# A gated attention block on eight cores: the index total moved to another PSUM bank, two dense weight slots put around the turning of the second outputs, and the closing scaling and stores shared by two engines

## The chip, the cores and the metric

The kernel runs as one program on all 8 cores of one Trainium2 chip. The metric is the device time in microseconds of the slowest core. Three runs of the kernel before took 472.08, 472.76 and 474.96 us; the median is 472.76 us.

## The reference

The input is a sequence of 512 tokens of width 2048, in float32, one layer.

```
u = rms_norm(x, norm_gain)
q_sb,k_sb,v_sb,z_sb, q_sa,k_sa,v_sa,z_sa, q_ix,k_ix,w_ix, g_sb,g_sa = split(u @ w_in)
o_sb = stick_breaking_attention(q_sb, k_sb, v_sb)             # 8 heads of 128
o_sa = indexed_sparse_attention(q_sa, k_sa, v_sa, q_ix, k_ix, w_ix)  # top 128 keys by index score
y_sb = (o_sb * silu(z_sb)) @ w_branch_sb
y_sa = (o_sa * silu(z_sa)) @ w_branch_sa
h    = x + (sigmoid(g_sb) * y_sb + sigmoid(g_sa) * y_sa) @ w_out
out  = rms_norm(h, final_norm_gain)
```

The index score of a query and a key is a sum over 16 index heads of a weighted relu of a dot product. The 128 best visible keys of each query are picked by it, and the softmax of the second branch runs over these alone.

## The kernel before

**Work per core.** Each core owns 64 of the 512 queries and computes everything for them. It normalises all 512 tokens itself. No core talks to another. Each core therefore streams all the weights once: 136 slots of 1 MB and one of 640 KB. A slot is 128 partitions by 2048 float32 values; it holds two row blocks of 1024 columns.

**The stream.** The list `STREAM` gives one fixed order of slots. SP issues one load for each slot in that order (L283 to L299). The slots lie in a ring of 11 buffers (`raw`), and late in the kernel 2 more (`late`) join it. From then on SP waits until TensorE has used slot n - 13 before it issues the load of slot n (L294). TensorE counts used slots in the semaphore `slot_used`, always in the order of the stream. Each matmul group in turn waits for its own slot to land (`arrived`).

**TensorE's order.** It is written out by hand. Dense slots (projections by `dense`, 8 matmuls of 512 columns each) are put between the attention steps so that ScalarE's evictions are hidden behind them. The stages are: turning the tokens; the first query projection and the index keys; eight score steps for `k_sb`; the projection `q_sa` with the index dots; the index total; eight score steps for `k_sa`; then twice eight weighted steps with `v_sb` and with `v_sa`; the four branch projections; the output projection; the closing norm.

**The index total (L946 to L949).** After the last of eight partial sums on VectorE (`index_score`) TensorE folds two halves of the partitions into one by a matmul into `STEP[0]`. VectorE adds the mask (`masked_score`, L677) and then starts on picking keys. `STEP[0]` and `STEP[1]` are also the banks into which the first weights are turned (`turn_weights(0, 0)` and `(1, 0)`). So TensorE waits for `pick_step`, the masked score, before it turns them. Next it turns `q_sa` into the bank `TURN`.

**The weighted steps with `v_sa` (k = 1).** In each step s TensorE runs `weighted_steps(s, 1)`, then the dense slots of `WITH_V[1][s]`, then `output_step(2s)` and `(2s + 1)`, which use slot `v_sa` s. `WITH_V[1]` deals 9 dense slots over 8 steps: one in each, and two in step 3. What is left, `y_sb1` slot 3, comes behind the loop. Then `turn_outputs(1)` turns the gathered outputs, VectorE multiplies them by the gate (`outputs(1)`, L715), and the projection `y_sa0` may start, since it reads `o_sa`. VectorE runs `gated_sb(1)` (L721) ahead of `outputs(1)`; it needs `y_sb1` to be finished.

**The tail.** The eight slots of each half of the output projection end the stream: `out0` 0 to 3, `out1` 0 to 3, `out0` 4 to 7, `out1` 4 to 7. The projection `out1` closes it. Then come the residual, the squares on ScalarE, a small matmul that sums them, and one chain of 1-column operations on VectorE and ScalarE for the root. VectorE scales both halves of the result by two factors (L812), and SP stores each half (L302) and waits for both stores. POOL loads the final gain (2 x 256 KB) once `v_sa` slot 7 has been used (L327 to L330).

Of the kernel before, what the change touches and what calls it, by code (L numbers as in the profile page):

```python
# [18 lines left out]
BANK = 512  # L19
# [20 lines left out]
STREAM = [("x", kt) for kt in range(QT)] + [("q_sb", 0), ("kix", 0)] + [("q_sb", s) for s in range(1, 8)]  # L40


def dealt(keys, counts):
    out, n = [], 0
    for c in counts:
        out.append(keys[n:n + c])
        n += c
    assert n == len(keys)
    return out
# [10 lines left out]
for k in range(2):  # L60
# [3 lines left out]
    if k == 0:  # L64
# [1 line left out]
STREAM += [("g2", 2), ("g2", 3)]  # L66

WITH_V = (dealt([("g2", s) for s in range(4, 8)] + [("g3", s) for s in range(6)], [1, 1, 1, 1, 1, 1, 2, 2]),
          dealt([("g3", 6), ("g3", 7)] + [("y_sb0", s) for s in range(4)] + [("y_sb1", s) for s in range(3)],
                [1, 1, 1, 2, 1, 1, 1, 1]))  # L70
for k in range(2):
    for s in range(8):
        STREAM += WITH_V[k][s] + [(("v_sb", "v_sa")[k], s)]
STREAM.append(("y_sb1", 3))
STREAM += [(f"y_sa{c}", s) for c in range(2) for s in range(4)]
STREAM += [(f"out{c}", s) for half in range(2) for c in range(2) for s in range(4 * half, 4 * half + 4)]
AT = {k: n for n, k in enumerate([k for k in STREAM if k[0] != "x"])}
# [19 lines left out]
def build():  # L97
    nc = bass.Bass("TRN2", target_bir_lowering=False, dynamic_dma_scratch_size=1024)
# [111 lines left out]
    def sem(name):  # L210
        return nc.alloc_semaphore(name)
# [28 lines left out]
    sig_ready, y_free, mix_step = sem("sig_ready"), sem("y_free"), sem("mix_step")  # L240
    mix_turned, mix_ready = sem("mix_turned"), sem("mix_ready")
    h_ready, hg_ready, fin_sq = sem("h_ready"), sem("hg_ready"), sem("fin_sq")
    fin_total, fin_step, fin_rooted, y_ready = sem("fin_total"), sem("fin_step"), sem("fin_rooted"), sem("y_ready")

    def used(eng, key):
        eng.wait_ge(slot_used, AT[key] + 1)
# [32 lines left out]
    with block:  # L279

        @block.sync
        def _(sp):
            sp.dma_start(xres[:, :, :].rearrange("p c n -> p (c n)"), x_res).then_inc(xres_loaded, 16)  # L283
            for stage, s in STREAM:
                if stage == "x":
                    sp.dma_start(xs[:, s, :], x_all[s]).then_inc(x_loaded[s], 16)
                    continue
                n = AT[stage, s]
                if RAW_RING <= n < WIDER:
                    sp.wait_ge(slot_used, n - RAW_RING + 1)  # L290
                elif WIDER <= n < WIDER + LATE:
                    sp.wait_ge(z_step, 2 * KT)
                elif n >= WIDER + LATE:
                    sp.wait_ge(slot_used, n - RAW_RING - LATE + 1)  # L294
                if stage == "kix":
                    dst, src = slot(n)[:, 0:KIXW], w_kix
                else:
                    dst, src = slot(n), weights[WSLOT[stage, s]]
                sp.dma_start(dst, src).then_inc(slot_loaded[SLOT_OF[n]], 16)  # L299
            for c in range(2):  # L300
                sp.wait_ge(y_ready, c + 1)
                sp.dma_start(y[:, BANK * c:BANK * c + BANK], hg[:, c, :]).then_inc(y_stored, 16)  # L302
            sp.wait_ge(y_stored, 32)

        @block.gpsimd
# [27 lines left out]
        def _(act):  # L333
# [227 lines left out]
            square_h(1)  # L561
            act.wait_ge(fin_step, 1)
            A(root[:, FIN_COL:FIN_COL + 1], var[:, FIN_COL:FIN_COL + 1], ACT.Sqrt).then_inc(fin_rooted, 1)

        @block.vector
        def _(dve):
# [5 lines left out]
            def reciprocal_root(col, step, first):  # L572
                v_, r_, t_, y_ = (a[:, col:col + 1] for a in (var, root, tmp, inv))
                V.reciprocal(y_, r_).then_inc(step, 1)
                dve.wait_ge(step, first + 2)
                V.tensor_scalar(t_, v_, y_, y_, ALU.mult, ALU.mult).then_inc(step, 1)
                dve.wait_ge(step, first + 3)
                V.tensor_scalar(t_, t_, -0.5, 1.5, ALU.mult, ALU.add).then_inc(step, 1)
                dve.wait_ge(step, first + 4)
                if col != FIN_COL:  # L580
                    V.tensor_tensor(rstd[:, col:col + 1], y_, t_, ALU.mult).then_inc(step, 1)
# [94 lines left out]

            def masked_score():  # L677
                dve.wait_ge(score_done, 1)
                V.tensor_tensor(score[own_rows, :], STEP[0][own_rows, :], visible[own_rows, :], ALU.add
                                ).then_inc(pick_step, 1)  # L680

            def find_top(r):
# [29 lines left out]
            def outputs(k):  # L712
                dve.wait_ge(o_turned, k + 1)
                dve.wait_ge(turn_free, TURNS[("z_sb", "z_sa")[k]] + 1)
                V.tensor_tensor((o_sb, o_sa)[k][:, :, :].rearrange("p h q -> p (h q)"), O_TURNED[:, :], silu[:, k, :],  # L715
                                ALU.mult).then_inc(o_ready, 1)

            def gated_sb(half):
                used(dve, (f"y_sb{half}", 3))
                dve.wait_ge(sig_ready, 1)  # L720
                V.tensor_tensor(mixed[:, half, :], unit_bank(f"y_sb{half}"), sig[:, half, :], ALU.mult).then_inc(y_free, 1)  # L721
# [74 lines left out]
                turned_weights(kt, 1)  # L796
            outputs(0)
            gated_sb(0)
            gated_sb(1)
            outputs(1)  # L800
            gated_sa(0)
            gated_sa(1)
            residual(0)
# [2 lines left out]
            variance(FIN_COL, TOTAL[:, 0:1], fin_step)  # L806
            dve.wait_ge(fin_rooted, 1)
            reciprocal_root(FIN_COL, fin_step, 0)
            dve.wait_ge(hg_ready, 2)
            for c in range(2):  # L810
                t = hg[:, c, :]
                V.tensor_scalar(t, t, inv[:, FIN_COL:FIN_COL + 1], tmp[:, FIN_COL:FIN_COL + 1], ALU.mult,  # L812
                                ALU.mult).then_inc(y_ready, 1)

        @block.tensor
        def _(pe):
# [16 lines left out]
            def dense(unit, s):  # L833
                if unit.startswith("out"):
                    tokens, slots = mix, 8
                    if s % 4 == 0:
                        pe.wait_ge(mix_ready, s // 4 + 1)
                else:
                    tokens, slots = (o_sb, 4) if unit.startswith("y_sb") else (o_sa, 4) if unit.startswith("y_sa") else (ut, 8)
                    if s == 0:  # L840
                        unit_free(unit)
                x = arrived(pe, (unit, s))
                for j in range(2):
                    t = 2 * s + j
                    a = t if tokens is not mix else 8 * (t // 8) + 2 * (t % 4) + t // 4 % 2
                    for b in range(2):
                        m = mm(unit_bank(unit)[OWN * b:OWN * b + OWN, :], tokens[:, a, :],
                               x[:, UNIT * j + BANK * b:UNIT * j + BANK * b + BANK], start=t == 0, stop=t == 2 * slots - 1)
                m.then_inc(slot_used, 1)

            def turn(unit):
                if TURNS[unit]:
                    pe.wait_ge(turn_free, TURNS[unit])
                pe.wait_ge(unit_out, AT_UNIT[unit] + 1)
                for g in range(4):
                    m = nc.tensor.transpose(TURN[:, P * g:P * g + P], sums[:, AT_UNIT[unit] % 2, P * g:P * g + P], ident[:, :])  # L856
                m.then_inc(turn_done, 1)
# [40 lines left out]
            def turn_weights(kt, k):  # L898
                t = QT * k + kt
                if kt >= 2 - k:  # L900
                    pe.wait_ge(a_ready, t - 1 + k)
                p = (p_sb, p_sa)[k]
                for i in range(kt, QT):
                    m = nc.tensor.transpose(turned_bank(kt, k)[:, P * (i - kt):P * (i - kt) + P],  # L904
                                            of_tile(p, i)[:, P * kt:P * kt + P], ident[:, :])
                m.then_inc(a_turned, 1)
# [38 lines left out]

            def index_total():  # L946
                pe.wait_ge(relu_used, PAIRS)
                nc.tensor.matmul(STEP[0][own_cols, :], fold[:, 0, :], acc[:, :], start=True, stop=True
                                 ).then_inc(score_done, 1)  # L949

            def weighted_steps(s, k):
# [38 lines left out]
            def turn_outputs(k):  # L990
                pe.wait_ge(o_out, k + 1)
                if k == 0:
                    pe.wait_ge(a_ready, 2 * QT)
                else:
                    pe.wait_ge(o_ready, 1)
                for e in range(HEADS // 2):
                    m = nc.tensor.transpose(O_TURNED[:, P * e:P * e + P], o_sums[:, P * e:P * e + P], ident[:, :])
                m.then_inc(o_turned, 1)
# [82 lines left out]
                dense("q_sa", s)  # L1081
            index_total()
            pe.wait_ge(sb_w, 3)
            pe.wait_ge(pick_step, 1)
            turn_weights(0, 0)
            turn_weights(1, 0)
            turn("q_sa")
            scores("k_sa")
            pe.wait_ge(pick_ready, 1)
# [7 lines left out]
            for k in range(2):  # L1097
                for s in range(8):
# [8 lines left out]
                    if k == 1 and s == 0:  # L1107
                        turn_outputs(0)

            dense("y_sb1", 3)  # L1110
            turn_outputs(1)
            for s in range(4):
                dense("y_sa0", s)
            for s in range(4):
# [74 lines left out]
```

## Time and profile before

| what | value |
|---|---|
| median of 3 runs | 472.76 us |
| the profiled execution's own time | 470.29 us |
| span of its slowest core, 5 | 468.7 us |
| spans of the other cores | 464.6 to 467.5 us |
| TensorE busy | 435.1 us (93%) |
| ScalarE busy | 115.5 us (25%) |
| VectorE busy | 80.2 us (17%) |
| weight queue, share of 16 DMA engines | 93.9%, 148.51 MB |
| mean granted clock of TensorE, core 5 | 0.989 |

Busy shares are over the whole span. The weight queue's share is the time its packets took, out of 16 engines for the whole span. Both the matrix engine and the DMA engines are busy for over nine tenths of the span, so what counts is which of the two sets the end, stage by stage. Times inside a trace are microseconds from the first instruction of the core; the profile is of core 5 if no other is named.

### The profile page before, as it was taken

The page shows a single profiled execution, that of the slowest core. Times are in us where ns is not written, and L with a number is a line of the kernel's source. Part 1 is how long each engine was busy: PE and PEld are TensorE (multiplying, and loading weights), DVE is VectorE, ACT ScalarE, POOL GpSimd, SP SyncE. Part 2 cuts the span into 40 slices and gives each one's busy share as a digit, 9 for nine tenths or more (in the row PEclk, how much of TensorE's full clock was granted, in tenths as well). Part 3 has the DMA queues.
Part 4 walks back from the last instruction along what each step waited for, and adds up shares of the span by engine and source line. Part 5 has one row for each costly group of instructions (what it writes and reads, how often), then busy time and mean ns, then how long its engine had stood idle before and what let it go on. Part 6 is the DMA issues. An engine that isn't in the chain of part 4 may idle for free.

```text
span 468.7 us, 6556 instructions; the slowest of 8 cores (464.6 to 468.7 us)
## 1 busy us (share of the span) xinstructions
PE 435.1 (93%) x2536; PEld 245.7 (52%) x2536; DVE 80.2 (17%) x158; ACT 115.5 (25%) x187; POOL 5.7 (1%) x16
## 2 busy tenths in 40 slices
PE   1579999999999998999999998999999999989973
PEld 1554345545555433555555556777768777733311
DVE  1660100000000275882101011010000000021012
ACT  3721141222222642322323204221121212102000
POOL 3000000000000000000000000000000000000000
PEclk9989999999999999999999999999999999999997
DMA  7999999999999999999999999998898999899971
GB/s 220 326 345 341 349 344 346 316 336 338 346 350 339 347 342 317 336 346 344 345 348 348 331 327 336 343 345 294 294 318 301 299 304 295 270 310 349 345 278 48
DMA packets 21214, 149.47 MB, mean 319 GB/s; under 512 B 2624, under 2 KB 2624, under 8 KB 3264
## 3 DMA queue, kind: packets, MB, share of 16 engines
q1 hardware_dynamic: 20736, 148.51, 93.9%
q0 software_dynamic: 160, 0.52, 0.4%
q8 instruction: 21, 0.34, 0.3%
q14 instruction: 9, 0.07, 0.1%
q10 hardware_dynamic: 288, 0.01, 0.0%
HBM read 148.51 MB, written 0.52 MB: 318 GB/s over the span
## 4 chain that ended last, share of the span: by engine, by line
PE 83%; DMA 6%; ACT 4%; DVE 3%; issue 3%; DVEq 0%; ACTq 0%; SPq 0%
PE banks L818 76%; DMA raw<-weights 5%; PE banks L887 3%; DMA xres<-x_res 1%; PE banks L868 1%; ACT junk_x L340 1%; PE banks L904 1%; PE banks L856 1%; DVE xs L592 1%; PE banks L1010 0%; ACT p_sa L448 0%; DVE acc L672 0%; ACT L535 0%; ACT L511 0%; ACT p_sb L410 0%
## 5 line engine op out<-in xcount | busy, mean ns | idle before, releaser
L818 PE MATMUL banks<-raw,ut 128*64 128x512 f32 (+1 forms) x600 | 133.1, 579 | 0.0
L818 PEld LDWEIGHTS banks<-raw,ut 128*64 128x64 f32 x600 | 39.4, 137 | 65.5 <-issue 64.0
L818 PE MATMUL banks<-xt,qp 128*128 128x512 f32 (+3 forms) x256 | 73.5, 440 | 0.0
L818 PEld LDWEIGHTS banks<-xt,qp 128*128 128x128 f32 x256 | 42.2, 190 | 31.6 <-issue 22.3
L456 ACT ACTIVATE au<-banks,gain 128x512 f32<-128x512 f32 x32 | 21.6, 687 | 98.0 <-PE banks L818 97.7
L374 ACT ACTIVATE qp<-banks,gain 128x512 f32<-128x512 f32 x32 | 20.3, 684 | 64.2 <-PE banks L887 64.2
L386 ACT ACTIVATE mapped<-banks 128x512 f32<-128x512 f32 x32 | 19.1, 598 | 55.2 <-PE banks L818 55.2
L818 PEld LDWEIGHTS banks<-raw,au 128*64 128x64 f32 x448 | 25.4, 137 | 9.8 <-issue 9.8
L818 PE MATMUL banks<-raw,q 128*64 128x256 f32 x256 | 30.3, 379 | 0.0
L818 PE MATMUL banks<-raw,mix 128*64 128x512 f32 x112 | 26.8, 627 | 3.2 <-DMA raw<-weights 3.2
L818 PE MATMUL banks<-raw,au 128*64 128x128 f32 x448 | 27.1, 273 | 1.4 <-ACT au L456 0.9
L818 PEld LDWEIGHTS banks<-raw,q 128*64 128x64 f32 x256 | 18.4, 137 | 16.1 <-issue 9.1
L868 PE MATMUL banks<-ident,xs 128*128 128x128 f32 x64 | 11.9, 369 | 10.1 <-DVE xs L592 10.1
L818 PEld LDWEIGHTS banks<-raw,mix 128*64 128x64 f32 x112 | 8.3, 142 | 20.7 <-issue 20.7
L887 PE MATMUL banks<-ident,mapped 128*128 128x128 f32 x128 | 16.7, 273 | 0.0
L868 PEld LDWEIGHTS banks<-ident,xs 128*128 128x128 f32 x64 | 10.9, 196 | 10.8 <-issue 10.8
L887 PEld LDWEIGHTS banks<-ident,mapped 128*128 128x128 f32 x128 | 14.8, 140 | 3.0 <-issue 1.6
L818 PE MATMUL banks<-a_sa_hi,xn_hi 128*128 128x512 f32 (+1 forms) x32 | 12.5, 390 | 0.0
L818 PE MATMUL banks<-raw,o_sa 128*64 128x512 f32 x56 | 12.4, 594 | 0.0
L818 PE MATMUL banks<-a_sb_hi,xn_hi 128*128 128x512 f32 (+1 forms) x32 | 12.4, 388 | 0.0
L818 PE MATMUL banks<-a_sa_hi,xn_lo 128*128 128x512 f32 (+1 forms) x32 | 11.8, 369 | 0.0
L818 PE MATMUL banks<-a_sb_hi,xn_lo 128*128 128x512 f32 (+1 forms) x32 | 11.8, 369 | 0.0
(157 smaller groups left out, 340.9 us busy)
## 6 DMA issues: line engine op xcount, KB each, us to landing
raw<-weights SPq DMA_DIRECT2D x128, 1024.0 KB, 23.5
late<-weights SPq DMA_DIRECT2D x8, 1024.0 KB, 11.0
xs<-x_all SPq DMA_DIRECT2D x4, 1024.0 KB, 12.7
raw<-w_kix SPq DMA_DIRECT2D x1, 640.0 KB, 19.9
xres<-x_res SPq DMA_DIRECT2D x1, 512.0 KB, 5.8
fgain<-fgain_in POOLq DMA_DIRECT2D x2, 256.0 KB, 11.0
y<-hg SPq DMA_DIRECT2D x2, 256.0 KB, 2.4
gain<-gain_in ACTq DMA_DIRECT2D x1, 8.0 KB, 6.0
```

What stands on the lines that cost most here:

```text
L340: A(junk_x[:, :], xs[:, kt, :], ACT.Square, accum_out=ss[:, kt:kt + 1]).then_inc(squared, 1)
L374: A(rows_of(qp[:, d % 2, :]), by_query(STEP[d % 2][:, :]), ACT.Copy, scale=gain[:, d:d + 1]).then_inc(qp_ready, 1)
L386: A(mapped[:, half, :, :, :], STEP[half][:, :].rearrange("p (a j d) -> p a j d", a=2, j=2), ACT.Copy).then_inc(mapped_ready, 1)
L456: A(au[:, d % 2, :, :], by_head(STEP[d % 2][:, :]), ACT.Copy, scale=gain[:, d:d + 1]).then_inc(au_ready, 1)
L592: V.tensor_scalar(x, x, rstd[:, kt:kt + 1], None, ALU.mult).then_inc(xs_ready, 1)
L818: return nc.tensor.matmul(out, a, b, start=start, stop=stop, skip_group_check=True)
L856: m = nc.tensor.transpose(TURN[:, P * g:P * g + P], sums[:, AT_UNIT[unit] % 2, P * g:P * g + P], ident[:, :])
L868: m = nc.tensor.transpose(bank[3 + b][:, P * t:P * t + P], xs[:, kt, P * d:P * d + P], ident[:, :])
L887: m = nc.tensor.transpose(STEP[j][:, P * pair:P * pair + P], mapped[:, pair // 2, pair % 2, j, :], ident[:, :])
L904: m = nc.tensor.transpose(turned_bank(kt, k)[:, P * (i - kt):P * (i - kt) + P], of_tile(p, i)[:, P * kt:P * kt + P], ident[:, :])
```

## The change

1. `index_total` writes the bank `TURN` instead of `STEP[0]`, and `masked_score` reads it there. TensorE's wait for `pick_step` moves from before `turn_weights(0, 0)` to behind `turn_weights(1, 0)`, before `turn("q_sa")`.
2. `WITH_V[1]` deals 8 dense slots, one to each step. Behind the loop TensorE runs `y_sb1` slot 2, then `turn_outputs(1)`, then `y_sb1` slot 3. The stream's order follows. VectorE runs `outputs(1)` ahead of `gated_sb(1)`.
3. In the closing, VectorE forms the product of the two factors (one 1-column operation more), ScalarE scales the left half by it and issues its store itself, and VectorE scales the right half as before and SP stores it.

```diff
 WITH_V = (dealt([("g2", s) for s in range(4, 8)] + [("g3", s) for s in range(6)], [1, 1, 1, 1, 1, 1, 2, 2]),
-          dealt([("g3", 6), ("g3", 7)] + [("y_sb0", s) for s in range(4)] + [("y_sb1", s) for s in range(3)],
-                [1, 1, 1, 2, 1, 1, 1, 1]))
+          dealt([("g3", 6), ("g3", 7)] + [("y_sb0", s) for s in range(4)] + [("y_sb1", s) for s in range(2)], [1] * 8))
...
-STREAM.append(("y_sb1", 3))
+STREAM += [("y_sb1", 2), ("y_sb1", 3)]
...
-            for c in range(2):
-                sp.wait_ge(y_ready, c + 1)
-                sp.dma_start(y[:, BANK * c:BANK * c + BANK], hg[:, c, :]).then_inc(y_stored, 16)
+            sp.wait_ge(y_right_ready, 1)
+            sp.dma_start(y[:, BANK:2 * BANK], hg[:, 1, :]).then_inc(y_stored, 16)
...
             A(root[:, FIN_COL:FIN_COL + 1], var[:, FIN_COL:FIN_COL + 1], ACT.Sqrt).then_inc(fin_rooted, 1)
+            act.wait_ge(fin_scale, 1)
+            act.wait_ge(hg_ready, 1)
+            A(hg[:, 0, :], hg[:, 0, :], ACT.Copy, scale=rstd[:, FIN_COL:FIN_COL + 1]).then_inc(y_left_ready, 1)
+            act.wait_ge(y_left_ready, 1)
+            act.dma_start(y[:, 0:BANK], hg[:, 0, :]).then_inc(y_stored, 16)
...
-                V.tensor_tensor(score[own_rows, :], STEP[0][own_rows, :], visible[own_rows, :], ALU.add
+                V.tensor_tensor(score[own_rows, :], TURN[own_rows, :], visible[own_rows, :], ALU.add
...
             gated_sb(0)
+            outputs(1)
             gated_sb(1)
-            outputs(1)
...
+            fin = slice(FIN_COL, FIN_COL + 1)
+            V.tensor_tensor(rstd[:, fin], inv[:, fin], tmp[:, fin], ALU.mult).then_inc(fin_scale, 1)
             dve.wait_ge(hg_ready, 2)
-            for c in range(2):
-                t = hg[:, c, :]
-                V.tensor_scalar(t, t, inv[:, FIN_COL:FIN_COL + 1], tmp[:, FIN_COL:FIN_COL + 1], ALU.mult,
-                                ALU.mult).then_inc(y_ready, 1)
+            V.tensor_scalar(hg[:, 1, :], hg[:, 1, :], inv[:, fin], tmp[:, fin], ALU.mult, ALU.mult).then_inc(y_right_ready, 1)
...
-                nc.tensor.matmul(STEP[0][own_cols, :], fold[:, 0, :], acc[:, :], start=True, stop=True
+                nc.tensor.matmul(TURN[own_cols, :], fold[:, 0, :], acc[:, :], start=True, stop=True
...
             index_total()
             pe.wait_ge(sb_w, 3)
-            pe.wait_ge(pick_step, 1)
             turn_weights(0, 0)
             turn_weights(1, 0)
+            pe.wait_ge(pick_step, 1)
             turn("q_sa")
...
+            dense("y_sb1", 2)
+            turn_outputs(1)
             dense("y_sb1", 3)
-            turn_outputs(1)
             for s in range(4):
                 dense("y_sa0", s)
```

## Rows read from the trace of the kernel before

**Rows 1.** Spans and granted clock of the two dies.

```profile
die 0 (median of its cores): 465.5 us, clock 0.993
die 1 (median of its cores): 466.4 us, clock 0.990
```

**Rows 2.** TensorE's waits: waited for, us in total, times, longest us.

```profile
PE banks L818 <- DMA raw<-weights: 3.2, 2, 3.0
PE banks L818 <- DVE o_sa L715: 1.3, 1, 1.3
```

**Rows 3.** Stretches: busy of each engine, PEclk, DMA share, GB/s.

```profile
354.00:411.00 57.00, 57.00 (x442) 41.79 (x440) 1.72 (x3) 10.71 (x16) 1.18 (x2) 1.00 0.89 294
420.00:433.00 13.00, 12.91 (x64) 4.54 (x62) 2.37 (x4) 2.30 (x3) 0.00 (x0) 1.00 1.01 346
408.00:410.00 2.00, 2.00 (x22) 1.02 (x18) 0.00 (x0) 0.60 (x1) 0.59 (x1) 1.00 0.53 139
```

**Rows 4.** The chain of waits near the end: start us, us, what.

```profile
428.96 24.57 DMA raw<-weights
...
453.67 7.18 PE banks L818 x24
```

**Rows 5.** Timeline around the index total: start us, us, engine, what.

```profile
179.76 1.04 PE L948 MATMUL banks<-acc,fold 128*64 128x512 f32 x2 [0.34 <-DVE acc L672]
180.91 0.68 DVE L679 TENSOR_TENSOR score<-banks,visible 64x512 f32<-64x512 f32 x1 [1.30 <-PE banks L948]
181.74 0.96 PE L904 MATMUL banks<-ident,p_sb 128*128 128x128 f32 x7 [0.94 <-DVE score L679]
```

**Rows 6.** Timeline of SP's issues: three successive loads and the last one.

```profile
401.26 0.33 SPq L299 DMA_DIRECT2D raw<-weights  x1
407.10 0.33 SPq L299 DMA_DIRECT2D raw<-weights  x1
408.84 0.33 SPq L299 DMA_DIRECT2D raw<-weights  x1
433.14 0.33 SPq L299 DMA_DIRECT2D raw<-weights  x1
```

**Rows 7.** The loads issued at 407.10, 408.84 and 433.14: us to landing.

```profile
raw<-weights SPq DMA_DIRECT2D x1, 1024.0 KB, 7.7
raw<-weights SPq DMA_DIRECT2D x1, 1024.0 KB, 12.2
raw<-weights SPq DMA_DIRECT2D x1, 1024.0 KB, 25.3
```

**Rows 8.** Timeline around the second outputs' turning.

```profile
410.40 0.66 PE L997 MATMUL banks<-ident,o_sums 128*128 128x128 f32 x4
411.27 0.68 DVE L715 TENSOR_TENSOR o_sa<-banks,silu 128x512 f32<-128x512 f32 x1
```

**Rows 9.** Stretches at the last slots, as Rows 3.

```profile
450.70:453.60 2.90, 0.00 (x0) 0.00 (x0) 0.00 (x0) 0.00 (x0) 0.00 (x0) 1.00 0.93 328
456.20:459.20 3.00, 3.00 (x10) 1.06 (x12) 0.00 (x0) 0.00 (x0) 0.00 (x0) 0.65 0.03 14
```

**Rows 10.** Timeline of the closing, core 5.

```profile
461.72 0.63 ACT L471 ACTIVATE junk_h<-h 128x512 f32<-128x512 f32 x1 [11.46 <-DVE h L735]
464.48 0.15 DVE L578 TENSOR_SCALAR tmp<-tmp 128x1 f32<-128x1 f32 x1
464.81 1.00 DVE L812 TENSOR_SCALAR hg<-hg,inv,tmp 128x512 f32<-128x512 f32 x2 [0.18 <-DVE tmp L578]
465.43 0.34 SPq L302 DMA_DIRECT2D y<-hg  x1
465.89 0.72 SPq L302 DMA_DIRECT2D y<-hg  x1
```

**Rows 11.** The second store's us to landing, and ScalarE's own load.

```profile
y<-hg SPq DMA_DIRECT2D x1, 256.0 KB, 2.5
gain<-gain_in ACTq DMA_DIRECT2D x1, 8.0 KB, 6.0
```

More of the change, by code:

```diff
@@ L242, in build @@
     h_ready, hg_ready, fin_sq = sem("h_ready"), sem("hg_ready"), sem("fin_sq")
-    fin_total, fin_step, fin_rooted, y_ready = sem("fin_total"), sem("fin_step"), sem("fin_rooted"), sem("y_ready")
+    y_left_ready, y_right_ready = sem("y_left_ready"), sem("y_right_ready")
+    fin_total, fin_step, fin_rooted, fin_scale = sem("fin_total"), sem("fin_step"), sem("fin_rooted"), sem("fin_scale")
     def used(eng, key):
```

## The prediction

> **What bounds the kernel now.** I read the spans first. The profiled execution took 470.29 us, its slowest core 468.7; the dies agree within 1 us, at 0.990 and 0.993 of the full clock [rows 1], so neither is disturbed. TensorE's waits come next. Two of them are what the change aims at: 0.9 us for the masked score [rows 5] and 1.3 us for `o_sa` [rows 2]. A third, 3.2 us in two waits for weights [rows 2], is the one to look at. Then the chain of waits near the end [rows 4]. It does not run through TensorE between 428.96 and 453.53: it runs through one load, issued at 428.96 and 24.57 us on its way, and three slots of matmuls follow it. So in the tail the kernel hangs on its loads, not on its matmuls.
>
> The stretches tell when that begins [rows 3]. From 354 to 411 TensorE is busy without a gap and the DMA engines only 0.89 of the time: there a load waits for TensorE to release a buffer. In 420 to 433 the DMA share is 1.01. The last real pause of the DMA engines lies at 408 to 410 (share 0.53). It ends with the load issued at 407.10 [rows 6], that of `out0` slot 2: a buffer is released, the load goes out, and some 2 us later bytes move. From there the queue only grows: the load issued at 407.10 lands after 7.7 us, the next after 12.2, the last, issued at 433.14, after 25.3 [rows 7].
>
> So the last landing, 433.14 + 25.3 = 458.4, is not set by when the last load is issued. It is set by when the queue was last empty and how many slots were then still to come. The price of a slot in a full queue: from the landing of the load of 408.84 (421.0) to 458.4 there are 12 slots, 3.12 us each; at the 346 GB/s of 420 to 433 a slot of 1.05 MB is 3.03 us. I take 3.1. TensorE's own slot in the output projection is shorter, about 1.75 us (the issues of 407.10 and 408.84, one dense slot's or one output step's work apart [rows 6]), so TensorE catches up with any load that lands and waits.
>
> **The index total.** TensorE ends it at 180.80 and starts the turning of weights at 181.74, after 0.94 us [rows 5]. In the new order it goes on at once; the 7 turnings last 0.96 us and end near 181.8. The masked score is ready at 180.91 + 0.68 = 181.59 and the moved wait, ahead of the turning of `q_sa`, finds it done, by a margin of 0.2 us. Queued behind that wait are the turning of `q_sa` and all of the `k_sa` scores. VectorE's mask keeps its time, and its low halves of the turned weights, behind it, wait for ScalarE, which starts 0.9 earlier. Gain: 0.9 us, at all of TensorE's times from there to 407, since no other wait for weights stands in rows 2 before the end. Bounds: 0 (the score ends up behind the turnings) to 0.94.
>
> **The dense slots.** TensorE does the same matmuls. The 1.3 us before `y_sa0` go [rows 2]: TensorE starts the turning at 410.40, and `o_sa` is ready at 411.27 + 0.68 = 411.95 [rows 8], because `gated_sb(1)` ran ahead of it. Now it comes first, and `y_sb1` slot 3 (1.75) lies behind the turning (0.66) and covers it. `y_sb1` slot 2 covers ScalarE's copy of the outputs (128 by 512, like the 0.63 us square of rows 10). So TensorE reaches `y_sa0` 1.4 us earlier (those 1.3 and the small gap ahead of the turning), 2.3 with the index total. Cover in step 3: it keeps one dense slot between the weighted step and its outputs, like its neighbours, none of which has a wait of note. `gated_sb(1)` comes later, and only `y_sa1` needs it, four slots on.
>
> But the releases of buffers move as well, and SP's loads hang on them, 13 slots on. Before, step 3 releases three buffers and each later step two, 1.74 apart and then 5.84 apart (401.26 to 407.10 [rows 6]). Now one of these comes a step later. In the order of the stream, every second load from there on is issued 5.84 - 1.74 = 4.1 us later, and the others at the same time as before. The load of `out0` slot 1, before at 401.26, goes out at 407.10 - 1.75 = 405.35. That of slot 2 stays at 407.10 and that of slot 3 at 408.84. The pause of the DMA engines then ends with slot 1, at 405.35, with one more slot to come than before: 15 instead of 14. The last landing moves by 3.1 - 1.75 = +1.35 us. With the index total's 0.9 taken off each issue: +0.45. TensorE's own 1.4 us behind the loop make the loads of `out1` 1 and later go out earlier, into a queue that is full: worth nothing. They come back as a longer wait for weights, 3.2 + 2.3 + 0.45 = about 6 us in rows 2's first line.
>
> **The closing.** The product (one column, 0.15 us like the operation in front of it [rows 10]) starts at 464.81 in place of the first scaling. ScalarE starts at about 465.1 after two waits, takes 0.63 (its square of the same shape) to 0.72, and issues at 465.9. The store needs 2.5 us [rows 11]: 468.35, against 465.89 + 2.5 = 468.38 now. The right half is issued near 465.6 and lands at 468.0. Gain 0.1 us. Bounds: gain 0.46, the distance of SP's two issues (465.43 and 465.89 [rows 10]); loss 3.5, if ScalarE's store took the 6.0 us of its only load of the kind [rows 11], which ran beside other loads at the start. I take 0.1, by the stores, the nearest rows. The Trainium skill (DMA: Bandwidth & Descriptors, "Issuing engines are not separate DMA queues") says that sharing DMAs between issuing engines saves only issue time, as all run on the same 16 engines; by that the closing could give 0.46 at most, and rows 10 give the issue as 0.72 us.
>
> **The sum.** -0.9 + 1.35 - 0.1 = +0.35 us. The profiled execution would go from 470.29 to 470.6. It lies 2.47 under the median of the runs, and I put the change on the median: 472.76 + 0.35 = 473.1 us. About 1% (4.7 us) is what a measurement of this kernel can tell from no change.
>
> **Rivals.**
> A, the queue is no bound (0.08): TensorE's 2.3 us arrive at the end with the closing's 0.1: 470.3. It needs the 12 last slots in 37.4 - 2.3 = 35.1 us, 2.9 each or some 358 GB/s, where rows 3 show 346 at a share of 1.01. Against it is the chain of rows 4.
> B, the later requests cost nothing, and the index total arrives (0.22): a lone load is mostly latency (7.7 us for 3.1 us of transfer [rows 7]), and the share 0.53 at 408 to 410 says the pause is ragged; the engines may take up the slot early. -0.9 - 0.1: 471.8.
> C, slower, the clock at the last slots (0.15): on core 5 TensorE stood still from 450.70 to 453.60 at clock 1.00, and in 456.2 to 459.2 had 0.65, a mix of its levels 2.4 and 1.2 GHz [rows 9]; the three slots at the end took 7.18 us [rows 4] in place of 5.25. With 6 us of waits instead of 3.2, the low level may lie over the last slot of the slowest core. That slot then takes 3.5 instead of 1.75, nothing hides it, and with the +0.35 it is 472.76 + 2.1 = 474.9. It decides once the granted clock is under 1.00 in the last 2 us before the residual. The Trainium skill (TensorE: Matmul & The Clock Gate, "HAM oscillation — how this bites in real kernels") says that where a slot's matmuls are shorter than the wait for its weights, the engine is throttled anew; the trace agrees on core 5, whose clock fell behind such a wait.
> D, slower, the index total's gain doesn't come (0.08): if the masked score ends behind the turnings, the wait only moves, and the +1.35 stands alone: 474.0.
>
> **How the numbers follow.** The forecast has 0.47: 473.1, its own range 472.0 to 474.2. The range over the cases is 470.4 to 475.6: it takes in B, C and D and most of A, and 0.7 beyond C for the spread of three runs (2.9 us). Faster by over 1% (under 468.0) is beyond even A with all bounds: 0.03. Slower by over 1% (over 477.5) needs C together with a slow store: 0.04. Within 1%: 0.93.
>
> **What would show it.** TensorE's wait for the score gone, the one for `o_sa` gone, the one for weights near 6 us on core 5 (some 5 on the others). The load of `out0` slot 1 issued 1.75 us before that of slot 2, and the DMA engines' last pause ahead of it. The last landing 0.2 to 0.8 us later, though TensorE starts `y_sa0` 2.3 earlier. Two stores, the later one ScalarE's. I am wrong if the last landing comes earlier by 0.5 or more (A or B), or if TensorE still waits between 300 and 400.

## The result and the profile after

The changed kernel took 475.07 us in the median of 22 runs, against 472.85 us for the kernel before in 22 runs. A few executions in both series lie between 497 and 502 us, where one die runs at a lower clock; they are left out of every ratio here, and without them the medians are 474.49 and 472.54 us. The ratio is 1.0044, with a 95% interval of 1.0029 to 1.0058: 2.1 us slower (1.4 to 2.7). The forecast was 473.1 us, +0.35. The sign held. The size did not: 475.07 lies inside the range over all cases (470.4 to 475.6), but outside the forecast's own (472.0 to 474.2).

The excess is not spread evenly. In the order in which the runs are listed, the changed kernel's first eleven have a median of 473.89 us and its last eight one of 475.6. The kernel before shows no such step (472.76 for its first eleven, 472.0 for its last six). The split was found in the numbers afterwards and has no known cause; it leaves open how much of the 2.1 us is the change's own price.

TensorE's waits on core 4, the slowest, from 420 us to the end (waited for, us in total, times, longest):

```profile
PE banks L821 <- DMA raw<-weights: 7.1, 6, 1.7
PE banks L821 <- ACT junk_h L470: 1.8, 1, 1.8
```

The wait for `o_sa` of [rows 2] is gone and so is the one for the score as a line of its own. In its place stand 7.1 us for weights in six waits. A further 1.5 us for weights lies ahead of 185 us, in a stage that the change does not touch. The chain of waits at the end (start us, us, what):

```profile
431.76 1.89 PE banks L821 x8
...
433.72 28.80 DMA raw<-weights
462.52 0.14 issue
462.65 1.95 PE banks L821 x8
```

In [rows 4] a load of 24.57 us ended in front of three slots of matmuls. Now the very last load hangs from 433.72 to 462.52, and one slot follows. TensorE no longer has any part in the end but those 1.95 us.

SP's issues of `out0` slots 0, 1, 2 and 3, to be compared with [rows 6] (where 401.26, 407.10 and 408.84 are slots 1, 2 and 3):

```profile
401.46 0.33 SPq L299 DMA_DIRECT2D raw<-weights  x1
...
407.30 0.33 SPq L299 DMA_DIRECT2D raw<-weights  x1
...
409.04 0.33 SPq L299 DMA_DIRECT2D raw<-weights  x1
...
410.76 0.33 SPq L299 DMA_DIRECT2D raw<-weights  x1
```

Slots 1, 2 and 3 now go out in the pattern in which slots 2, 3 and the next one went out before, behind the long gap of 5.84 us. Counted from the last matmul of `q_sa` slot 7, in the mean of eight cores, slot 1 goes out at 225.8 us, where slot 2 was the first behind that gap before, at 227.7. The stretches around them, columns as in [rows 3]:

```profile
404.00:406.00 2.00, 2.00 (x13) 1.39 (x13) 0.00 (x0) 1.16 (x2) 0.00 (x0) 1.00 1.07 410
408.00:410.00 2.00, 2.00 (x24) 1.22 (x22) 0.00 (x0) 0.60 (x1) 0.40 (x1) 1.00 0.44 66
...
425.00:455.00 30.00, 25.70 (x120) 8.41 (x118) 2.77 (x4) 2.60 (x4) 0.00 (x0) 1.00 1.00 337
```

The last pause of the DMA engines stands between the same times of the trace as before (share 0.44 at 408 to 410, 0.53 in [rows 3]; this execution runs some 1.5 us late by then), but it is ended by the load of slot 1, with 15 slots to come, not 14. That is the step the forecast rested on.

Two things make this trace a poor partner for the one of before. This execution reached the end of `q_sa` 2.1 us later (181.3 against 179.2 us, mean of eight cores), in a stretch that both kernels share line for line, with 1.1 us of waits for weights there in the mean, where the trace of before has none. And its spans are 4.4 us longer in the mean, twice what the timed runs say. So the account below starts at the end of `q_sa`, just ahead of the first changed line, and the timed ratios of each chip have the last word. The kernel before was traced once, so every difference between traces rests on that one execution. Two kernels below, e3 and e7, leave its stream of loads as it is and were traced on other chips; their last landings agree with it within 0.1 us.

### The profile page after: what moved, and what is told of

Its sections match the earlier page's. It is cut to its first block, busy times and chain, and to the rows that moved or that the text cites. A ratio compares the mean times of both kernels' runs of the same rounds, so it can differ in the third digit from the quotient of the medians.

```text
span 472.6 us, 6559 instructions; the slowest of 8 cores (468.0 to 472.6 us)
## 1 busy us (share of the span) xinstructions
PE 432.5 (92%) x2536; PEld 243.0 (51%) x2536; DVE 80.1 (17%) x158; ACT 116.4 (25%) x188; POOL 5.7 (1%) x16
## 4 chain that ended last, share of the span: by engine, by line
PE 75%; DMA 15%; ACT 4%; DVE 3%; issue 3%; DVEq 0%; SPq 0%; ACTq 0%
PE banks L821 69%; DMA raw<-weights 13%; PE banks L890 2%; DMA xs<-x_all 2%; ACT junk_x L339 1%; PE banks L871 1%; PE banks L907 1%; PE banks L859 1%; DVE xs L596 1%; ACT p_sa L447 0%; DVE xt L601 0%; DVE acc L676 0%; ACT L534 0%; ACT L510 0%; ACT p_sb L409 0%
## 5 line engine op out<-in xcount | busy, mean ns | idle before, releaser
L871 PE MATMUL banks<-ident,xs 128*128 128x128 f32 x64 | 9.3, 311 | 11.5 <-DVE xs L596 11.5
L871 PEld LDWEIGHTS banks<-ident,xs 128*128 128x128 f32 x64 | 8.7, 164 | 12.0 <-issue 12.0
```

The lines of the kernel that those rows point to most:

```text
L871: m = nc.tensor.transpose(bank[3 + b][:, P * t:P * t + P], xs[:, kt, P * d:P * d + P], ident[:, :])
```

## The experiments

The kernels of one group ran on one chip beside the kernel before: e1 to e4 (kernel before near 469.2 us), e5 to e8 (near 470.0), e9 to e11 (near 473.6), and e12 (near 469.1). Q is the theory that the queue of loads sets the end, W that TensorE's own time does. The table gives the ratio to the kernel before, and from the traces, as means over eight cores, the time from the last matmul of `q_sa` slot 7 to the last landing, TensorE's waits for weights from 425 us on, and the time from the last slot's last matmul to the end of the span.

| kernel | ratio, 95% interval | to last landing | waits | closing |
|---|---|---|---|---|
| before | 1 | 277.07 | 2.3 | 7.84 |
| e1 index total | 0.9991 (0.9976 to 1.0005) | 276.43 | 2.5 | 7.98 |
| e2 slots | 1.0019 (1.0006 to 1.0032) | 278.47 | 4.8 | 7.85 |
| e3 closing | too few runs for an interval | 277.17 | 2.5 | 8.08 |
| e4 ten slots in the loop | 0.9991 (0.9978 to 1.0005) | 276.01 | 0.05 | 7.80 |
| e5 early final gain | 0.9956 (0.9941 to 0.9971) | 275.50 | 1.2 | 7.93 |
| e6 whole change | 1.0021 (1.0002 to 1.0041) | 278.00 | 4.8 | 8.09 |
| e7 TensorE held up | too few runs for an interval | 277.06 | 1.5 | 8.01 |
| e8 e1, swap, early gain | 0.9941 (0.9902 to 0.9979) | 274.62 | 0.9 | 7.95 |
| e9 two buffers | 0.9961 (0.9945 to 0.9978) | 277.23 | 2.6 | 7.85 |
| e10 e8 and two buffers | 0.994 (0.9919 to 0.9962) | 275.87 | 1.4 | 8.01 |
| e11 change, gain, buffers | 0.9937 (0.9916 to 0.9958) | 276.67 | 2.6 | 8.00 |
| e12 whole change | 1.0021 (1.0009 to 1.0033) | 277.87 | 4.8 | 8.03 |
| the first trace of the change | 1.0044 (1.0029 to 1.0058) | 279.19 | 5.6 | 8.14 |

In the traces of e9 to e11 and in the first trace of the change TensorE waits 0.4 to 1.1 us for weights ahead of 185 us, in all others 0.25 us or less. Their landings are not to be compared with the first row.

**e1_index: the index total alone.** Its diff is part 1 of the change.

> Part 1 of the change alone: the index total in the turning bank, the wait for the masked score behind the first two turnings. Theory Q (the queue of loads sets the end: the last pause of the DMA engines, near 408 us, and the slots still to come, and between 0 and 300 us the queue is never empty): TensorE's wait of 0.9 us goes, but in the trace of the changed kernel TensorE waits for weights at g0 slots 4 and 7, 10 to 25 us behind the index total (0.9 and 0.7 us on core 0), so most of it comes back there: -0.3 us, between -0.9 and 0. Rival W (TensorE's own time sets all of it up to 408 us, as predicted): -0.9 us.

TensorE's time from the end of `q_sa` slot 7 to the end of slot `k_sa` 0 falls from 9.65 to 9.11 us, so the gain is 0.54 us, not 0.94. It is not lost behind, as theory Q had it here: from there to `g2` slot 2 the two kernels agree (88.4 and 88.5 us), with no wait for weights in between on any core. The last landing comes 0.64 us earlier; the timed runs say -0.4 us (-1.1 to +0.2), which by itself is no clear gain. Where the other 0.4 us stayed is seen in the timeline of TensorE and VectorE in the changed kernel, core 4 (start us, us, engine, what, idle before and its end):

```profile
182.24 1.04 PE L951 MATMUL banks<-acc,fold 128*64 128x512 f32 x2 [0.35 <-DVE acc L676]
183.21 0.98 PE L907 MATMUL banks<-ident,p_sb 128*128 128x128 f32 x7
184.43 0.63 PE L859 MATMUL banks<-ident,sums 128*128 128x128 f32 x4 [0.23 <-issue]
...
183.38 0.68 DVE L683 TENSOR_TENSOR score<-banks,visible 64x512 f32<-64x512 f32 x1 [1.30 <-PE banks L951]
```

The turnings do start at once. The score is ready at 184.06 and the turnings end at 184.19, but the turning of `q_sa` starts at 184.43, 0.23 us behind them. In the kernel before it started while the last weights were still being turned (they end at 182.70 on core 5, [rows 5]):

```profile
182.53 0.60 PE L856 MATMUL banks<-ident,sums 128*128 128x128 f32 x4
```

In the mean of eight cores it started 0.16 us ahead of their end, and with the moved wait it starts 0.23 to 0.25 us behind it, in every trace that has the moved wait: that is the missing 0.4 us. The trace also shows what fills it. TensorE passes the moved wait (L1089) at 184.11. Behind it stand the two waits of `turn("q_sa")` itself (L856, L857). What they wait for is there, but they are taken one after the other, at 184.21 and 184.32, and only then come the weights of the turning, at 184.40. In the kernel before these two waits passed at 181.8 and 181.9, while the turnings ran.

**e2_slots: the dense slots alone.** Part 2 of the change.

> Part 2 alone: eight dense slots in the loop, two around the second outputs' turning. Theory Q: the load of out0 slot 1 goes out 4.1 us later and the last pause ends with one slot more to come: +1.35 us, up to +2 with slots at 3.15 us and a ragged pause. Rival W (TensorE's time sets the end): -1.4 us. Rival B of the prediction (later requests cost nothing): 0.

+0.9 us timed (+0.3 to +1.5), +1.40 us at the last landing, +0.8 us in span (467.05 against 466.25 in the mean, with 0.57 us less ahead of `q_sa`'s end). TensorE reaches `y_sa0` 1.3 us earlier, and its waits for weights at the end double to 4.8 us: the 1.3 us turned into waiting, and the later landings came on top. W, which had -1.4 us, is out.

**e3_closing: the closing alone.** Part 3 of the change.

> Part 3 alone: ScalarE scales and stores the left half. By the prediction's step: -0.1 us. Rival: ScalarE's store is slow, +0.3 to +1 us (the changed kernel's page shows it landing after 2.7 us, SP's after 2.5). If parts 1 to 3 do not add up to the whole (+2.1 us), they interact.

From the last slot's last matmul to the end e3 takes 8.08 us in the mean of its cores. Over the nine traces with the old closing that time lies between 7.80 and 8.01, 7.91 in the mean; over the five with the new one between 8.00 and 8.14, 8.07 in the mean. So the closing costs about 0.15 us. The timeline of the changed kernel's core 4:

```profile
468.25 0.15 DVE L582 TENSOR_SCALAR tmp<-tmp 128x1 f32<-128x1 f32 x1
468.51 0.16 DVE L814 TENSOR_TENSOR rstd<-inv,tmp 128x1 f32<-128x1 f32 x1
468.82 0.72 ACT L565 ACTIVATE hg<-hg,rstd 128x512 f32<-128x512 f32 x1 [1.32 <-DVE rstd L814]
468.97 0.55 DVE L816 TENSOR_SCALAR hg<-hg,inv,tmp 128x512 f32<-128x512 f32 x1 [0.30 <-issue]
469.59 0.35 SPq L301 DMA_DIRECT2D y<-hg  x1
469.62 0.37 ACTq L567 DMA_DIRECT2D y<-hg  x1
```

The last factor ends at 468.40. The two stores go out 1.19 and 1.22 us behind it, together. In [rows 10] the factor ended at 464.63 and SP issued 0.80 and 1.26 us behind it. So the later store gains 0.04 us, and the earlier one comes 0.4 us later, since VectorE scales its half only 0.30 us after the product. Issued together, the later one lands 2.7 to 2.8 us after its issue (means of eight cores, five traces), one behind the other 2.5 to 2.7 (nine traces). SP's store of the pair takes 2.54 us, where SP's first store took 2.37, so both are slower together. ScalarE's takes 0.2 us more than SP's beside it; whether that is the company or the engine that issues it, no run tells apart. e3 has too few runs for its ratio to show 0.15 us; the figure rests on the traces alone.

**e4_ten: the opposite of part 2.**

```diff
-          dealt([("g3", 6), ("g3", 7)] + ... + [("y_sb1", s) for s in range(3)], [1, 1, 1, 2, 1, 1, 1, 1]))
+          dealt([("g3", 6), ("g3", 7)] + ... + [("y_sb1", s) for s in range(4)], [1, 1, 1, 2, 1, 1, 2, 1]))
...
-STREAM.append(("y_sb1", 3))
...
-            dense("y_sb1", 3)
             turn_outputs(1)
```

> The opposite of part 2, on the kernel before: all ten dense slots inside the loop (two in steps 3 and 6), none behind it, so TensorE stands bare for ScalarE's copy of the outputs, the turning and the gate (1 us more than before). Theory Q: one more slot is released ahead of the last pause, so one slot fewer is to come: -1.35 us although TensorE waits more. Rival W: +1 us, by TensorE's longer wait behind the loop.

The last landing comes 1.06 us earlier, although TensorE has two waits behind the loop with nothing to cover them. These are its waits from 405 us on, on the slowest core:

```profile
PE banks L817 <- ACT junk_h L470: 1.8, 1, 1.8
PE banks L817 <- DVE o_sa L714: 1.2, 1, 1.2
PE banks L996 <- ACT o_sums L461: 1.0, 1, 1.0
```

No wait for weights is left, and the chain runs through TensorE alone:

```profile
433.75 0.59 PE banks L1002 x4
434.33 22.47 PE banks L817 x104
```

104 matmuls in 22.47 us are 216 ns each, without a gap. So the queue gave 1.06 us, and TensorE now sets the end: its last slot ends 0.84 us earlier, counted as the landings are. The mean span is 1.0 us shorter; the timed runs say -0.4 us (-1.0 to +0.2) and don't settle how much arrives. With e2 the rule holds in both directions: a slot moved behind the last pause costs 1.4 us at the last landing, a slot moved ahead of it gives 1.1.

**e7_hold: TensorE held up, the stream untouched.**

```diff
-                for e in range(HEADS // 2):
+                for e in [e for again in range(4 if k else 1) for e in range(HEADS // 2)]:
                     m = nc.tensor.transpose(O_TURNED[...], o_sums[...], ident[:, :])
```

> The kernel before, with the turning of the second outputs done four times over (12 more matmuls of 128 columns, the same values): TensorE reaches y_sa0 1.8 us later, the stream of loads keeps its order. Theory Q: TensorE's time behind the loop is worth nothing as long as it stays under the 2.2 us of its waits for weights at the end: 0, at most +0.4, and the waits at the end shrink to 0.4 us. Rival W: +1.8 us.

TensorE's turning grows on the chain of the slowest core, and the last load ends the wait all the same:

```profile
411.37 1.92 PE banks L997 x16
...
435.30 23.17 DMA raw<-weights
458.47 0.14 issue
458.60 1.95 PE banks L818 x8
```

From the end of `v_sa` slot 7 to the end of the first slot of `y_sa0` TensorE needs 6.8 us in place of 5.5, and the last landing stays (277.06 against 277.07 us). The waits for weights shrink from 2.3 to 1.5 us. Its spans are 0.1 us longer in the mean, and the two of its runs that a ratio can use took 469.5 and 469.9 us, beside 470.0 for the kernel before. TensorE's time behind the loop is worth nothing as long as its waits for weights can take it up; this is the clearest of the runs against W, which had +1.8.

**e5_fgain: half a slot's bytes out of the full queue.**

```diff
+    fgain = at("fgain", [2, BANK], F, at_sb)
...
-            used(pool, ("v_sa", 7))
+            used(pool, ("v_sb", 7))
```

> The kernel before, with the final gain (2 x 256 KB) loaded behind v_sb slot 7, into the place of a_sb, instead of behind v_sa slot 7: half a slot's bytes move out of the stretch where the queue is full into the one where the DMA engines rest a tenth of the time. Theory Q (last pause plus bytes still to come): -1.5 us. Rival W (TensorE's time sets the end): 0. Rival: small transfers only fill holes: 0.

-2.1 us timed (-1.4 to -2.8), and 1.57 us at the last landing. TensorE does the same work. In 412 to 420 the kernel before moved 290 GB/s at a share of 1.00 on its slowest core; e5 on its own:

```profile
354.00:411.00 57.00, 57.00 (x446) 41.88 (x440) 1.38 (x2) 10.71 (x16) 0.00 (x0) 1.00 0.95 308
...
412.00:420.00 8.00, 6.99 (x34) 2.92 (x36) 0.62 (x2) 0.00 (x0) 0.00 (x0) 1.00 1.02 328
```

The DMA share of 354 to 411 rises from 0.91 to 0.95 in the mean of the eight cores. This line is of core 0; [rows 3] with its 0.89 is of core 5.

**e6_after and e12_after: the whole change again.**

> The changed kernel again, on the chip and beside the runs of these experiments. If the parts add up (index total -0.4, slots +0.9, closing +0.25 by the spans of its cores): +0.8 us. If the whole holds something that no part does: +2.1 us as first measured.

> The changed kernel a third time. It cost 0.44% where the kernel before took 472.85 us, and 0.21% on a chip where the kernel before took 469.98. Theory L: on chips whose loads move more slowly (the kernel before over 472 us; TensorE waits for weights in the k_sb and k_sa stages) the change costs about 2.1 us, since a slot in the full queue costs more and part of the index total's gain is lost behind it; on chips with the kernel before near 470 us it costs about 1.1 us. Rival: the two figures differ by chance, and both kinds of chip give about 1.5 us.

Both give 1.0021: +1.0 us (+0.1 to +1.9, and +0.4 to +1.5). The parts, by their traces, add up to -0.64 + 1.40 + 0.16 = +0.9; the two traces of the whole, last landing and closing together, have +1.1 and +0.9 (closing against the 7.91 of the old one). So no interaction of the parts shows on these chips. The third run fell on a chip of the quicker kind, so it says nothing on theory L.

**e8_best.** Part 1, the early gain, and `outputs(1)` ahead of `gated_sb(1)`; slots and closing as before.

> The kernel before with part 1 (index total), VectorE's outputs(1) ahead of gated_sb(1) (TensorE 0.6 us earlier, stream unchanged) and the early final gain; dense slots and closing as before. Theory Q: -0.5 from the index total, 0 from the swap, -1.5 from the gain: -2.0 us. Rival W: -0.9 - 0.6: -1.5 us, with e5_fgain at 0.

-2.8 us (-4.6 to -1.0), -2.45 us at the last landing, where e1 and e5 add up to -2.2. One expectation in it missed: the swap on VectorE gave nothing, the wait for `o_sa` stays 1.3 us. In the kernel before `gated_sb(1)` had run beside the turning, and `outputs(1)` began 0.21 us behind the turning [rows 8]; ahead of `gated_sb(1)` it begins 0.17 us behind it.

**e9_buffers, e10_best_buffers, e11_after_all: two more buffers at the end of the ring.** The last 14 slots (15 in e11) get two buffers where `xn_hi` lay.

```diff
+WIDEST, LAST = AT["out0", 2], 2
...
+                elif WIDEST <= n < WIDEST + LAST:
+                    sp.wait_ge(au_done, 2 * KT)
+                elif n >= WIDEST + LAST:
+                    sp.wait_ge(slot_used, n - RAW_RING - LATE - LAST + 1)
```

> The kernel before with two more buffers for the last 14 slots: the loads of out0 slots 2 and 3 go into the place of xn_hi as soon as the last weighted step has ended (near 405 us), instead of waiting for a released buffer until 407.1 and 408.8. Nothing of TensorE's order changes. Theory Q: the pause of the DMA engines near 408 to 410 us (1.1 us of idle time) closes, the last landing comes 1.0 us earlier: -1.0 us. Rival W (TensorE's time sets the end) and rival B (issues cost nothing): 0.

> e8_best with the same two buffers. Theory Q: in e8 the waits for weights at the end are down to 0.85 us, so of the 1.0 us at most that comes, then TensorE's time sets the end: -0.8 us against e8, -3.3 us against before. Rival (e8 is already at TensorE's bound): as e8, -2.5 us.

> The changed kernel with the early final gain and the two buffers, here for out0 slots 1 and 2. Its slots around the turning save TensorE 1.4 us and cost the queue one slot. Theory Q: the queue still sets its end: index total -0.55, early gain -1.6, the pause now ended by an issue at 403.4 (15 slots) instead of 407.1 (14 slots), -0.6, closing +0.25: -2.5 us against before, so behind e10. Rival: with room in the queue part 2 pays by TensorE's 1.4 us, and it is 0.5 us or more ahead of e10.

e9 gives -1.8 us (-2.6 to -1.0), more than the 1.0 expected; it leaves TensorE's work as it is, so its gain too is the queue's. e10 gives -2.8 us (-3.8 to -1.8) and e11 -3.0 (-4.0 to -2.0). The two intervals overlap almost wholly, so they do not tell whether part 2 pays once the queue has room, and neither e10 nor e8 can be called the better, as they ran on different chips. e8, e10 and e11 each beat the kernel before on their own chip, and the change loses to it on all three of its own.

## Why the prediction was right or wrong

**What bounds the kernel** was read rightly. The end hangs on the last pause of the DMA engines and the slots still to come. e2, e4, e5 and e7 show it from four sides: TensorE's time behind the loop is worth nothing while it still waits for weights, and a slot or its bytes moved across the pause is worth its share of a full queue.

**The dense slots, +1.35 us.** Measured +1.40 at the last landing in e2, and +0.9 (+0.3 to +1.5) in its timed runs. Slot 1 goes out 1.7 us before the place of slot 2 (1.75 forecast). The wait for `o_sa` went and came back as a wait for weights, as written; that it stood there "because `gated_sb(1)` ran ahead" was misread, as e8 shows, and it was the slot around the turning that covered it. TensorE reaches `y_sa0` 1.8 to 1.9 us earlier in e6 and e12, not 2.3. TensorE's waits in the tail were put near 6 us on core 5 and 5 elsewhere; the first trace has 7.1 on core 4, the mean of all cores is 5.6 there and 4.8 in e6 and e12.

**The index total, -0.9 us.** This step failed in size. "The moved wait finds it done, by a margin of 0.2 us" compared the end of the score with the end of the turnings. The row that mattered was the next one: the turning of `q_sa` used to start 0.16 us ahead of that end, and two more waits now stand behind the moved one. The gain is 0.54 us at TensorE.

**The closing, -0.1 us.** This step failed in sign, by little: +0.15 us. It put the right half's issue at 465.6, 1.0 us behind the last factor, and it is 1.19; it left out the 0.30 us that VectorE stands between the product and the scaling. And it gave both stores the time of stores issued one behind the other. The Trainium skill's rule of the prediction (DMA: Bandwidth & Descriptors, "Issuing engines are not separate DMA queues"), that another issuing engine saves issue time only, fits: nothing but issue time was there to be had, 0.04 us came, and each of the two stores took some 0.2 us longer than its counterpart before.

**The sum.** With the measured sizes it is -0.54 + 1.40 + 0.16 = +1.0 us, and two chips give +1.0; their last landings come 0.9 and 0.8 us later (0.2 to 0.8 forecast). In the first measurement it is +2.1. What makes the other 1 us is open. Its first eleven runs, 1.35 us above the kernel before, are close to the +1.0 of the other chips, and the last eight make most of the rest. The first trace points to slower loads: 1.1 us of waits for weights ahead of 185 us and 0.24 us between there and 300 us, where they swallow some of the index total's gain; in e1, e2, e3, e6 and e12 these are 0.0 to 0.25 and 0.0 to 0.16. Its last twelve slots take 37.2 us from landing to landing, against 36.6 in e6 and e12. The chip of e9 to e11 is of the same kind, with the kernel before near 473.6 us, 0.4 to 0.7 us of such waits ahead of 185 us and up to 1.0 us between there and 300 (e11). The whole change was not run there, so this is an argument and not a finding. My sum priced the change on one execution without such waits and set it on a median that lay 2.5 us above it. That 475.07 still lies in the range over all cases is luck: the range reached so far up for rival C, whose clock did not come, and for the spread of three runs.

**The rivals.** A (all of TensorE's 2.3 us arrive) is out by e7. B (later requests cost nothing) is out by e2. D (the index total gains nothing) is half true. C, the clock, did not come: the granted clock at the last slot of core 4 is 1.00, where [rows 9] had 0.65 on core 5 shortly before the end:

```profile
462.00:464.70 2.70, 2.09 (x10) 0.57 (x8) 0.00 (x1) 0.00 (x0) 0.00 (x0) 1.00 0.00 0
```

It is 1.00 over the last four slots of all eight cores in this trace, in e6 and in e12. The total wait grew to 7.1 us here, but the longest single one is 1.7 us, where core 5 of the kernel before stood still for 3.0 us ahead of its drop. So the rule weighed there (the Trainium skill, TensorE: Matmul & The Clock Gate, "HAM oscillation — how this bites in real kernels") did not bite in the tail of these traces.

## What to carry to other kernels

Where two resources are both over nine tenths busy, find the last pause of the one that ends the chain and count what is still to come behind it: work taken off the other resource behind that pause comes back as waiting, and work whose order moves a buffer's release across the pause costs or gives its time in the full queue. Reordering compute reorders the releases that the loads wait for, so price every moved block on the load queue as well. When a wait is moved behind other work, compare it with the start of the instruction it now guards, not with the end of the work in front, and count the waits that stand behind it.

## What was not expected of the hardware

A load of 0.5 MB that is spread over partitions from 8 KB of source costs 1.6 us at the last landing when it falls into the full queue (e5), as much as its bytes at 330 GB/s, and nothing that the traces show when it is issued where the DMA engines rest. Two stores of 256 KB issued within 0.03 us of each other from SP and ScalarE landed 2.77 us after the later issue, against 2.57 for two that SP issued 0.46 us apart (means over five and nine traces). Waits that stand one behind the other cost TensorE 0.11 us each once the first is met, even where the others have long been met (184.11, 184.21 and 184.32 us at the index total); they are free while matmuls in front of them still run. VectorE began an operation that takes two 1-column factors 0.30 us after an operation of one column, although nothing that the profile shows held it.
